# A four-mixer decoder trunk on eight cores: gates written as 1 + tanh(z/2), table loads placed by the plan, and first and last pieces cut smaller

## What was changed

Each sigmoid gate s is replaced by t = tanh(z/2), and the product s * y by (1 + t) * y, which is twice as large; the factor 0.5 is put into the scale behind the convolution and into the addition of the output projection. The planner knows for every function which table sets hold it, and where it changes the set it now places the load itself. Of the first half's weights for gate and value, the slot `cf0` comes in two transfers of one channel pair's weights each, and the second block of x waits for `cf0`, while `cf1` waits for a part of that x block; gate and value run in two groups of channels, each over both blocks. Of the four diagonals all but the first wait for the first block's norm. In the last half the last 512 positions of the down projection, and their final norm and store, are done in pieces of 256, and the planner's transfer rate is 225 in place of 250. The arena grows from 206000 to 212832 bytes per partition, and the weights' layout in DRAM is changed to fit the two transfers.

```diff
...
-                    if e == "act" and t.table is not None and t.table != table[0] and not (t.table == "exp" and table[0] == "ln"):
-                        table[0] = t.table
+                    if e == "act" and t.table is not None and table[0] not in t.table:
+                        table[0] = t.load = t.table[0]
...
-    TABLE = {AF.Gelu: "gelu", AF.Exp: "exp", AF.Ln: "ln", AF.Sigmoid: "sig", AF.Silu: "silu"}
+    LOGEXP, EXPS = "natural_log_exp_and_others", "exp_and_others"
+    TABLE = {AF.Gelu: ("gelu_and_others",), AF.Exp: (EXPS, LOGEXP), AF.Ln: (LOGEXP,), AF.Silu: ("silu_and_others",),
+             AF.Tanh: (EXPS, "gelu_and_others", "silu_and_others")}
...
-                    rd = [xs[:, 6:8, :]]
+                    rd = [W0["cf0"].all()]
...
+    W0 = {}
+
...
-        W = {}
+        W = W0 if H == 0 else {}
...
+
+        def wl_parts(name, src, n, after):
+
+            t = W[name] = Tile([n], BF16, pool=p_w)
+            for i in range(2):
+                cs = slice(i * n // 2, (i + 1) * n // 2)
+                dma("pool", t[:, cs], src[:, cs], list(after), [t[:, cs]], "%s%d" % (name, i), 64 * n * 4, shift=-60.0)
...
-            dep = [] if H else [xs0[:, 6:8, :]]
+            dep = [] if H else [W0["cf1"].all()]
...
-            at = w3(W["cf%d" % (c // 2)], 0, 8, 512)
+            at = w3(W["cf%d" % (c // 2)], c % 2 * 2048, 8, 256)
...
-            pe(group(pg.all(), at, 2 * (c % 2) + 1, xr(b)), [512] * 8)
-            pe(group(pa.all(), at, 2 * (c % 2), xr(b)), [512] * 8)
-            sg = bft()
-            act(sg.all(), pg.all(), AF.Sigmoid)
-            tt(yglu[:, c, 30 + b * NB:30 + (b + 1) * NB], pa.all(), sg.all(), ALU.mult)
+            pe(group(pg.all(), at, 1, xr(b)), [512] * 8)
+            pe(group(pa.all(), at, 0, xr(b)), [512] * 8)
+            sg = f32t()
+            act(sg.all(), pg.all(), AF.Tanh, scale=0.5)
+            stt(yglu[:, c, 30 + b * NB:30 + (b + 1) * NB], sg.all(), 1.0, pa.all(), ALU.add, ALU.mult)
...
-                    ts(ac.all(), yglu[:, c, 0:HT], wc(0), ALU.mult, sm[:, SM_CVB + c:SM_CVB + c + 1], ALU.add, rate=1.0)
+                    ts(ac.all(), yglu[:, c, 0:HT], wc(0), ALU.mult, rate=1.5)
...
-                acopy(yC[:, c, :], ac.all())
+                act(yC[:, c, :], ac.all(), AF.Identity, bias=sm[:, SM_CVB + c:SM_CVB + c + 1], scale=0.5)
...
-            vec("dve", dg, 3968, lambda: nc.vector.tensor_tensor(out=dg.ap, in0=idb.ap, in1=cw.ap, op=ALU.mult), [idb, cw])
+            vec("dve", dg, 3968, lambda: nc.vector.tensor_tensor(out=dg.ap, in0=idb.ap, in1=cw.ap, op=ALU.mult), [idb, cw] + ([xn[:, 7, 0:NB]] if c else []))
...
-            pe([mmp(p.all(), dg[:, k, :], yglu[:, c, b * NB + k:b * NB + k + NB], k == 0, k == 30) for k in range(31)], [512] * 31)
-            act(yC[:, c, b * NB:(b + 1) * NB], p.all(), AF.Identity, bias=sm[:, SM_CVB + c:SM_CVB + c + 1])
+            for k0 in range(0, 31, 8):
+                ks = range(k0, min(k0 + 8, 31))
+                pe([mmp(p.all(), dg[:, k, :], yglu[:, c, b * NB + k:b * NB + k + NB], k == 0, k == 30) for k in ks], [512] * len(ks))
+            act(yC[:, c, b * NB:(b + 1) * NB], p.all(), AF.Identity, bias=sm[:, SM_CVB + c:SM_CVB + c + 1], scale=0.5)
...
-            s = bft()
-            act(s.all(), pg.all(), AF.Sigmoid)
+            s = f32t()
+            act(s.all(), pg.all(), AF.Tanh, scale=0.5)
...
-                    tt(xcur[:, j, cs], pb.all(), s.all(), ALU.mult)
+                    stt(xcur[:, j, cs], s.all(), 1.0, pb.all(), ALU.add, ALU.mult)
...
-                    tt(m.all(), pb.all(), s.all(), ALU.mult)
+                    stt(m.all(), s.all(), 1.0, pb.all(), ALU.add, ALU.mult)
...
-            tt(m.all(), pb.all(), s.all(), ALU.mult)
+            stt(m.all(), s.all(), 1.0, pb.all(), ALU.add, ALU.mult)
...
-        def square_acc(key, j, b):
+        def square_acc(key, j, c0, n):
...
-                n2[(key, b)] = bank()
-            stat = n2[(key, b)]
-            s = bft()
-            act(s.all(), xcur[:, j, b * NB:(b + 1) * NB], AF.Square)
-            pe([mmp(stat.all(), onesb.all(), s.all(), j == 0, j == 7)], [512], reserve=0)
+                n2[(key, c0)] = bank((n,))
+            stat = n2[(key, c0)]
+            s = bft((n,))
+            act(s.all(), xcur[:, j, c0:c0 + n], AF.Square)
+            pe([mmp(stat.all(), onesb.all(), s.all(), j == 0, j == 7)], [n], reserve=0)
...
-            tt(xcur[:, j, cs], xcur[:, j, cs], p.all(), ALU.add)
-            square_acc("f", j, b)
+            stt(xcur[:, j, cs], p.all(), 0.5, xcur[:, j, cs], ALU.mult, ALU.add)
+            square_acc("f", j, b * NB, NB)
...
-            rs = stat_rstd(n2[("f", b)].all(), 1.0 / D)
+            rs = stat_rstd(n2[("f", b * NB)].all(), 1.0 / D)
...
-        def down_unit(j, b):
-            p = bank()
-            cs = slice(b * NB, (b + 1) * NB)
+        def down_unit(j, c0, n):
+            p = bank((n,))
+            cs = slice(c0, c0 + n)
...
-            pe([mmp(p.all(), w[:, f * 128:(f + 1) * 128], gT[:, f, cs], f == 0, f == 21) for f in range(22)], [512] * 22)
+            pe([mmp(p.all(), w[:, f * 128:(f + 1) * 128], gT[:, f, cs], f == 0, f == 21) for f in range(22)], [n] * 22)
...
-                square_acc("y", j, b)
-            elif b == 1:
+                for o in range(0, n, PART):
+                    square_acc("y", j, c0 + o, PART)
+            elif c0:
...
-        def final_unit(b):
-            cs = slice(b * NB, (b + 1) * NB)
-            rs = stat_rstd(n2[("y", b)].all(), 1.0 / D)
+        def final_unit(c0, n):
+            cs = slice(c0, c0 + n)
+            rs = stat_rstd(n2[("y", c0)].all(), 1.0 / D, f32t((n,)))
...
-                dma("sp", y_d[j * 128:(j + 1) * 128, t0 + b * NB:t0 + (b + 1) * NB], xcur[:, j, cs], [xcur[:, j, cs]], [], "y%d%d" % (j, b), 128 * NB * 4)
+                dma("sp", y_d[j * 128:(j + 1) * 128, t0 + c0:t0 + c0 + n], xcur[:, j, cs], [xcur[:, j, cs]], [], "y%d%d" % (j, c0), 128 * n * 4)
...
-            unit(-60.3, lambda: (wl("cf0", *win(2), after=[xs[:, 4:6, :]]), wl("cf1", *win(3), after=[xs[:, 6:8, :]])))
-            for b in range(2):
-                for c in range(4):
-                    unit(b * 40 + c * 3.45, lambda c=c, b=b: glu_unit(c, b))
-                    unit(b * 40 + 13.8 + c * 6.62, lambda c=c, b=b: conv_pe(c, b))
+            unit(-60.3, lambda: wl_parts("cf0", *win(2), [xs[:, 4:6, :]]))
+            unit(-60.1, lambda: wl("cf1", *win(3), after=[xs0[:, 2:4, :]]))
+            for g in range(2):
+                for b in range(2):
+                    for c in (2 * g, 2 * g + 1):
+                        o = g * 40.2 + b * 20.1 + c % 2 * 3.45
+                        unit(o, lambda c=c, b=b: glu_unit(c, b))
+                        unit(g * 40.2 + b * 20.1 + 6.9 + c % 2 * 6.62, lambda c=c, b=b: conv_pe(c, b))
...
+        PART = 256 if last else NB
...
-            for b in range(2):
-                unit(d0 + (j * 9.5 + b * 4.75 if j < 4 or not last else 38 + b * 19 + (j - 4) * 4.75), lambda j=j, b=b: down_unit(j, b))
+            if j < 4 or not last:
+                for b in range(2):
+                    unit(d0 + j * 9.5 + b * 4.75, lambda j=j, b=b: down_unit(j, b * NB, NB))
+            else:
+                for c0, n in ((0, NB), (NB, 256), (NB + 256, 256)):
+                    unit(d0 + 38 + c0 * 0.0371 + (j - 4) * n * 0.0093, lambda j=j, c0=c0, n=n: down_unit(j, c0, n))
...
-            for b in range(2):
-                unit(d0 + 73 + b - (16 if last and b == 0 else 0), lambda b=b: final_unit(b))
+            for c0 in range(0, HT, PART):
+                unit(d0 + (38 + max(c0 + PART, NB) * 0.0371 + 1 + c0 * 0.001 if last else 73 + c0 / NB), lambda c0=c0: final_unit(c0, PART))
...
-                unit(T["qkv"] + (-62, -14, 0, 7)[c], lambda c=c: diag_unit(c))
+                unit(T["qkv"] + (-62, -14.8, 14, 21)[c], lambda c=c: diag_unit(c))
...
-            unit(n0 - (0.5 if H or b == 0 else 16), ld)
+            unit(n0 - (0.5 if H or b == 0 else 45.2), ld)
...
-    order = PL.run(dma_rate=250e3, dma_lat=2.0, table_cost=1.3, table_slack=12.0, ahead=40.0)
+    order = PL.run(dma_rate=225e3, dma_lat=2.0, table_cost=1.3, table_slack=12.0, ahead=40.0)
...
+        if t.load is not None:
+            P.add("act", (lambda t=t: nc.scalar.preload_act_table_set(t.load)))
...
```

## The program it belongs to

```python
for l in range(2):                                     # x: (8, 2048, 1024) float32
    xn = rmsnorm(x, norm_mix[l])
    z_a, z_b, q, k, v, z_d, z_g = split(xn @ w_in[l])  # 8448 columns in all
    y_a = spatial_gating(gelu(z_a))                    # chunks of 128 positions
    a, gate = split(z_b)
    y_b = silu(layernorm(depthwise_conv31(a * sigmoid(gate)) + cv_b))
    y_c = sliding_window_attention(rotary(q), rotary(k), v, sinks)   # window 128, 8 heads
    bg, cg, h = split(z_d)
    y_d = bg * depthwise_conv3(cg * h)
    branch = [y @ w_branch[l][n] for n, y in enumerate((y_a, y_b, y_c, y_d))]
    x = x + sum(sigmoid(z_g[n]) * branch[n] for n in range(4)) @ w_out[l]
    hn = rmsnorm(x, norm_ffn[l])
    gate, up = split(hn @ w_gate_up[l])                # 2 x 2816 columns
    x = x + (silu(gate) * up) @ w_down[l]
return rmsnorm(x, norm_final)
```

## The kernel as it stood

| | |
|---|---|
| time, median of 3 runs | 2532.87 us |
| profiled execution: its own time | 2530.34 us |
| profiled execution: span of the slowest core | 2529.3 us |
| TensorE (PE) busy | 2464.3 us, 97% |
| VectorE (DVE) busy | 1427.2 us, 56% |
| ScalarE (ACT) busy | 1185.1 us, 47% |
| GpSimd (POOL) busy | 450.2 us, 18% |
| ScalarE's table loads | 318, 408.0 us together |
| TensorE busy, 0 to 40 us | 15.69 us, granted clock 0.79 |
| TensorE busy, 2500 to 2530 us | 17.57 us, granted clock 0.85 |
| mean granted TensorE clock of the cores | 0.990 to 0.994 |

### Profiler output for the unedited kernel

The page is one execution under the profiler, slowest core; times in us unless marked ns, Lnnn a source line. Parts: engine busy times, 40 slices in busy tenths (PEclk is TensorE's granted clock), DMA queues, the critical chain, the costliest instruction groups (busy, mean ns, idle before and its releaser), DMA issues.

```text
span 2529.3 us, 35812 instructions; the slowest of 8 cores (2520.4 to 2529.3 us)
## 1 busy us (share of the span) xinstructions
PE 2464.3 (97%) x12322; PEld 1127.8 (45%) x12322; DVE 1427.2 (56%) x2244; ACT 1185.1 (47%) x1970; POOL 450.2 (18%) x488
## 2 busy tenths in 40 slices
PE   5999999999999999999999999999999899999998
PEld 1444444444444444444444444444444344444443
DVE  4167443799647543599927544379955664433112
ACT  2165984411126797422106699541114669823111
POOL 0041234000004223200003223400000322330000
PEclk8999999999999999999999999999999999999999
DMA  7122247533552336734364225743336323373433
GB/s 158 34 51 51 51 101 164 99 71 73 114 121 51 54 60 130 160 74 81 61 150 85 50 51 108 169 91 74 67 69 134 71 51 63 70 156 67 79 58 90
DMA packets 48769, 221.97 MB, mean 88 GB/s; under 512 B 4688, under 2 KB 4944, under 8 KB 37840
## 3 DMA queue, kind: packets, MB, share of 16 engines
q0 software_dynamic: 26496, 163.59, 36.7%
q1 hardware_dynamic: 22096, 56.10, 6.9%
HBM read 366.47 MB, written 16.78 MB: 152 GB/s over the span
## 4 chain that ended last, share of the span: by engine, by line
PE 92%; DMA 3%; ACT 2%; DVE 2%; issue 1%; POOL 0%; SPq 0%; DVEq 0%; ACTq 0%; POOLq 0%
PE psum L782 91%; DMA arena<-x 2%; PE psum L786 1%; DVE arena L850 1%; DMA y<-arena 1%; ACT arena L816 1%; ACT L816 1%; DMA arena<-rope 1%; DVE arena L843 0%; DVE arena L833 0%; ACT arena L822 0%; POOL arena L833 0%; SPq L868 0%; DVEq L156 0%; DVE arena L1050 0%
## 5 line engine op out<-in xcount | busy, mean ns | idle before, releaser
L782 PE MATMUL psum<-arena 128*128 128x512 bf16 (+4 forms) x11826 | 2441.5, 364 | 51.2 <-ACT arena L816 23.5
L782 PEld LDWEIGHTS psum<-arena 128*128 128x128 bf16 (+2 forms) x11826 | 1099.0, 98 | 1373.6 <-issue 129.9
L833 DVE TENSOR_TENSOR arena<-psum,arena 128x512 f32<-128x512 f32 (+1 forms) x576 | 387.5, 687 | 553.8 <-PE psum L782 306.2
L850 DVE SCALAR_TENSOR_TENSOR arena<-arena 128x1024 f32<-128x1024 bf16 (+3 forms) x648 | 615.7, 991 | 53.5 <-ACT arena L816 44.9
L816 ACT ACTIVATE arena<-psum 128x512 bf16<-128x512 f32 (+1 forms) x536 | 311.3, 597 | 655.3 <-PE psum L782 653.2
L816 ACT ACT_TABLE_LOAD x318 | 408.0, 1283 | 64.2 <-PE psum L782 44.2
L833 POOL TENSOR_TENSOR arena<-arena 128x512 bf16<-128x512 f32 (+1 forms) x264 | 329.8, 1256 | 439.6 <-DVE arena L833 403.6
L816 ACT ACTIVATE arena<-arena 128x512 bf16<-128x512 f32 (+3 forms) x356 | 194.7, 576 | 278.9 <-DVE arena L833 236.8
L833 DVE TENSOR_TENSOR arena<-arena,psum 128x512 f32<-128x512 f32 (+1 forms) x160 | 109.0, 686 | 275.3 <-PE psum L782 273.5
L822 ACT COPY arena<-psum 128x1024 bf16<-128x1024 bf16 (+2 forms) x96 | 81.5, 849 | 180.0 <-PE psum L782 122.6
L816 ACT ACTIVATE arena<-psum,arena 128x256 bf16<-128x256 f32 (+3 forms) x284 | 138.4, 489 | 57.4 <-PE psum L782 54.0
(11 more groups left out here) (17 smaller groups left out, 161.4 us busy)
## 6 DMA issues: line engine op xcount, KB each, us to landing
arena<-wgu POOLq DMA_DIRECT2D x44, 1024.0 KB, 8.8
arena<-win POOLq DMA_DIRECT2D x48, 768.0 KB, 7.5
arena<-win POOLq DMA_DIRECT2D x28, 1024.0 KB, 10.5
arena<-wdn POOLq DMA_DIRECT2D x32, 704.0 KB, 6.6
arena<-x SPq DMA_DIRECT2D x24, 512.0 KB, 9.5
arena<-wbr POOLq DMA_DIRECT2D x16, 768.0 KB, 9.8
arena<-wout POOLq DMA_DIRECT2D x8, 1024.0 KB, 13.5
xmid<-arena SPq DMA_DIRECT2D x16, 512.0 KB, 8.9
```

The lines of the kernel that those rows point to most:

```text
L782: return ((lambda: nc.tensor.matmul(o.ap, lhsT=l.ap, rhs=r.ap, start=start, stop=stop)), [l, r], [o])
L833: vec(eng, o, nel(a), lambda: eo.tensor_tensor(out=o.ap, in0=a.ap, in1=b.ap, op=op), [a, b], shift=shift)
L850: vec("dve", o, nel(a), lambda: nc.vector.scalar_tensor_tensor(out=o.ap, in0=a.ap, scalar=(sc.ap if isinstance(sc, Ref) else sc), in1=b.ap ...
```

## Expected

TensorE, busy for 97% of the span, was taken to bound the kernel. Gains of 11 (start) + 2.5 (end) + 1 (table loads) + 2 (wait) = 16.5 us gave 2516 us, range 2504 to 2528.

## On the chip

The kernel now needs 0.84% less time.

| | before | after |
|---|---|---|
| time, median | 2533.13 us (4 runs, 2530.97 to 2533.78) | 2511.82 us (4 runs, 2510.1 to 2512.57) |
| ratio to before, 95% interval | | 0.9916 [0.9899, 0.9934] |
| span of the slowest core in the profiled execution | 2529.3 us | 2511.4 us (the execution's own time: 2512.57) |

The account below looks back on a forecast made before the run.

Parts of the forecast that it names:

- the start: First x blocks and weights: TensorE loses about 30 us instead of 41 before running unbroken, a gain of 11 us.
- the table loads: ScalarE's 318 loads, 408 us, are mostly hidden behind TensorE; fewer give perhaps 1 us.
- two small ones: The end, 2.5 us in the sum, and the wait at the last half's rotary tables, 2 us.
- The end: After TensorE's last long run, 12.5 us of work follow; half the columns should save about 3.5 us.
- shorter matmuls: At the kernel's end, the shorter matmuls take back about 1 us of the saving.
- The middle: The single 8.9 us TensorE wait at the last half's rotary tables may shrink under the new plan: 2 us.

## Afterwards

### Why the prediction was right

The forecast was 2516 us, with 2504 to 2528 as the range, and faster; 2511.82 us was measured. The gain at the start had the size that was forecast, by a path that held in part; one term, the table loads, was far too small, and two small ones brought less than was put down.

**The main cause.** About half of the 21.3 us is won in the first 50 us of the kernel, because x, the first weights and the normalised x are there earlier and TensorE runs without a break from 32.12 instead of 46.23 us. With the start put back, the planner's rule on transfers and its rate included (only the first weight slot still came in two transfers), the kernel took 2522.98 us, 11.4 us more than the changed one by its ratio to the kernel before (0.9961 [0.9946, 0.9975] against 0.9916 [0.9899, 0.9934]); in its trace 9.1 us of that lie in the first of the four halves and none in the second and third. The traces of the two kernels say the same: by 150 us TensorE has loaded 573 weight tiles in the kernel before and 630 in the changed one, as means over the cores, and 57 matmuls of 0.216 us are 12.3 us; by 50 us it is 61 and 117. Most of the rest, about 8 us, is the table loads that are gone.

**The start: 11 us forecast, 11.4 us lost when it was undone.** The prediction had the second x block (positions 512 to 1023) at 38 to 42 us and TensorE at work from about 20 to 42 us on what needs only the first block, then waiting a few microseconds. In the trace TensorE begins at 20.10 us as forecast, but stops at 28.36 us, after 24 of the 94 matmuls that were ready for it in that account, since the plan puts the matmuls of the second block's norm there. The first quarter of the block is there at 31.27 us, some 7 us ahead of the forecast, and so TensorE stands only 3.8 us. That the size came out is therefore partly luck: a stop that was not foreseen, and a block that came sooner. (The prediction also took 14.69 us for the landing of the first x block; the trace has that at 14.20 us, and 14.69 us is the start of the transfers of the second.) The account left out one line of the change: the planner no longer holds work back while a transfer is under way. With the old order of transfers, of gate-and-value work and of the four diagonal matrices put back but that rule (and the planner's transfer rate of 225) kept, the kernel lost only 4.8 us (0.9935 [0.9916, 0.9955]): one core still stood 5.3 us for x, another did not stand at all, because more ready work came ahead of the matmuls that wait. The rule and the rate together make up the difference of 6.6 us, within intervals that overlap; the traces put it at 4.8 us in the first of the four halves. Which of the two does it was not measured.

**The parts of the start don't add up, and should not.** With VectorE's products for the four diagonal matrices of the convolution put ahead of the first norm again, and nothing else, the loss was 4.3 us (0.9933 [0.9916, 0.9950]; 4.9 us by the count of weight loads). With the old order of the transfers alone it was 13.7 us (0.9970 [0.9958, 0.9981]), more than the whole old start, since gate and value now run over two groups of channels and both x blocks and need the second block after some 20 us of work. A new order of the work and the order of the transfers that feeds it are one change.

**The table loads: 1 us forecast, about 8 us measured.** This is the step that failed in size. The prediction called the 408 us of loads mostly hidden behind TensorE and put the term at 1 us, without a number for what TensorE loses behind them. With 208 loads more of a set that was already there, and every other instruction in its place, the kernel took 7.9 us more (0.9947 [0.9931, 0.9964]); with the loads brought back by another choice of set and a new plan it took 8.6 us more (0.9950 [0.9933, 0.9967]). The interval of each just touches that of the changed kernel, but the second half, which neither the new start nor the new end reaches, bears them out: it takes 598.1 us in the kernel before, 596.1 us in the changed one and again 598.1 us with the added loads, on every core to within 0.1 us. The list of waits could not show this: TensorE's listed idle time there rose by only 0.8 us for the 1.9 us that the added loads cost. That the ends of matmuls are modelled, so that short delays vanish in the model, is a likely reason and is not shown. The count of matmuls in a fixed window does show the cost. In a window of 585 us in the second half TensorE loaded 2966 weight tiles in the changed kernel and 2958 both with the added loads and in the kernel before. The trace has 1283 ns for each load. The Trainium skill, page "ScalarE: Activation LUTs", section "What ACT_TABLE_LOAD costs", states about 1283 ns too, and some 1380 ns of draining on top for a switch; on the first the trace agrees, and of the second it shows nothing: in the kernel with the added loads, one that kept the set began at 256.41 us and the next activation at 257.70 us, and in the changed kernel, at a load that changes the set from the one with the logarithm to the one with the exponential, the activation ahead ended at 51.62 us, the load began at 51.64 us and the next activation at 52.93 us. The same page's section "Table sets: the hidden batching unit" lists tanh with exp in one set. That is one of the three sets from which the plan takes the gates' tanh, and the count of loads on the profile's pages, 318 before and 93 after, agrees with it.

**The end: 3.5 us less 1 us for shorter matmuls forecast, 1.6 us less 0.3 us in the traces.** The last multiplies did shrink from 5.39 to 3.25 us. But the last addition stood some 1.9 us on VectorE behind the eight multiplies of the piece before it. This was read from the traces and not tried by itself.

**The middle: 2 us forecast, nothing on the slowest core.** The single wait of TensorE at the last half's rotary tables, which the new plan was to shrink, went from 8.9 to 11.0 us. The sum came out within 5 us of the forecast because the table loads paid about 7 us more than was put down, and the wait and the end paid 3 us less; that is luck in part.

Start, loads and end make 11.4 + 7.9 + 1.3 = 20.6 of 21.3 us. Each of the first two carries an interval of about 6 us to either side, so the closeness of the sum is luck as well, and half by half it does not close. The third half became 4.2 us shorter, and the added loads bring back only 1.4 us of that (2.1 us where another choice of set and a new plan brought them), the old start nothing: some 2 to 3 us there have no cause that a run shows. In the first half the two overlap, 9.1 + 3.6 us for a gain of 11.3.

### What to carry to other kernels

Time on an engine that is busy for half the span and shows few waits may still cost: look at how much work the bounding engine gets done in a window of fixed length, not only at its listed idle time. Where a planner or a person fixes the order of the work, order the transfers to match it, and make sure that what waits for a late transfer stands behind all the work that doesn't. When an end is cut into pieces, look at what the in-order engine does for the piece ahead just as the last one arrives.

### What was not expected of the hardware

Cores that do the same work drift further apart at the stores of the third half. In the changed kernel cores 1 and 5 are 3.6 us apart after the first half (675.67 and 679.26 us at the fourth store of x) and still 3.6 us apart at the first store of the third (1910.70 and 1914.30 us). The timelines of their queues, core 1 and then core 5:

```profile
1910.70 10.41 SPq L874 DMA_DIRECT2D y<-arena  x16
1927.18 6.79 SPq L874 DMA_DIRECT2D arena<-rope  x2
```

```profile
1914.30 22.86 SPq L874 DMA_DIRECT2D y<-arena  x16
1947.56 5.38 SPq L874 DMA_DIRECT2D arena<-rope  x2
```

The later core takes twice as long to issue its sixteen stores and starts the rotary tables, which go into the same buffer, 20.4 us later; its longest wait of TensorE there is 11.0 us, the earlier core's 2.0 us. The spans end at 2500.1 and 2511.4 us: of these 11.3 us, 3.6 were there before the stores and 7.7 came behind them. The slowest core sets the time, so some of this may still be there to be had. That the cores' stores contend with each other is an explanation that fits; no run tested it.
